# A later slot for the turned keys, gate sums in two short-form parts, and a last output half in quarters, in a hybrid decoder layer

## The diff under test

The keys are turned in half 5 (behind half of the slot's projections) and not in half 4, and VectorE weights them at the end of slot 2, behind that slot's scan, and not at its start. The gate's sums `g_acc` are split in a high part (ScalarE) and a low part (VectorE); two fp32r products for each half, behind the output products of the tiles 0 and 1, take the place of one float32 product for each half ahead of them. The second half of the last output tile is made in two quarters of 256 columns, each in a bank of its own, and its statistics are taken in three pieces. The root is refined with three instructions, not four, in the output norm and in the norm of each head.

```diff
-                if half == 4:
+                if half == 5:
                     for n in range(2):
                         pe.wait_ge(m_drained[n], m_count(n, i, F_MK))
                         if n == 0:
                             pe.wait_ge(conv_done, i * 2 + 1)
                         transposes(n, [m_k[:, cc * P:(cc + 1) * P] for cc in range(4 * n, 4 * n + 4)])
...
-            pe.wait_ge(g_acc_step, KT)
-            pe.wait_ge(y_staged, 2 * NH)
-            pe.wait_ge(dec_drained, 1)
-            for n in range(2):
-                t.matmul(gate_ps[n][:], ones[:], g_acc[:, halves(n)], start=True, stop=True).then_inc(gate_filled, 1)
...
+            def last_quarters():
+
+                n = NC - 1
+                for q in range(2):
+                    cols_q = slice(HALF + q * HALF // 2, HALF + (q + 1) * HALF // 2)
+                    for k in range(KT):
+                        y = [z[n % Y_BUFS][:, k] for z in (yH, yL)]
+                        ins = split_product(last_ps[q], y, (hH[:, k, cols_q], hL[:, k, cols_q]), k, KT)
+                    ins.then_inc(filled[1], 1)
...
                     for half in range(2):
                         out_product(n, half, k)
+            pe.wait_ge(g_accH_done, 2)
+            pe.wait_ge(g_accL_done, 1)
+            pe.wait_ge(y_staged, 2 * NH)
+            for n in range(2):
+                t.matmul(gate_ps[n][:], onesH[:], g_accH[:, halves(n)], start=True, stop=False)
+                t.matmul(gate_ps[n][:], onesH[:], g_accL[:, halves(n)], start=False, stop=True).then_inc(gate_filled, 1)
...
             act.wait_ge(yT_done, 2 * KT)
+            act.wait_ge(g_acc_step, KT)
+            a.activation(onesH[:], ones[:], ACT.Copy).then_inc(g_accH_done, 1)
+            a.activation(g_accH[:], g_acc[:], ACT.Copy).then_inc(g_accH_done, 1)
...
-                link(v.tensor_tensor(tmp, y, y, ALU.mult))
-                link(v.scalar_tensor_tensor(out=tmp, in0=var, scalar=EPS, in1=tmp, op0=ALU.add, op1=ALU.mult))
-                link(v.tensor_scalar(tmp, tmp, -0.5, 1.5, ALU.mult, ALU.add))
-                link(v.tensor_tensor(y, y, tmp, ALU.mult))
+                link(v.scalar_tensor_tensor(out=tmp, in0=var, scalar=EPS, in1=y, op0=ALU.add, op1=ALU.mult))
+                link(v.scalar_tensor_tensor(out=tmp, in0=tmp, scalar=-0.5, in1=y, op0=ALU.mult, op1=ALU.mult))
+                link(v.scalar_tensor_tensor(out=y, in0=tmp, scalar=1.5, in1=y, op0=ALU.add, op1=ALU.mult))
...
             def place2(i, s):
...
+                if s == 2:
+                    weighted_keys(i)
...
                     if s == 2:
-                        weighted_keys(i)
                         conv_bound(i, 1)
...
             w_out_low(7, 2 * KT)
+            dve.wait_ge(g_accH_done, 2)
+            v.tensor_tensor(g_accL[:], g_acc[:], g_accH[:], ALU.subtract).then_inc(g_accL_done, 1)
...
+                if last:
+                    pieces = [(slice(0, HALF), out_ps[n % 3][0][:], 0, 1),
+                              (slice(HALF, HALF + Q), last_ps[0], 1, 1), (slice(HALF + Q, D), last_ps[1], 1, 2)]
+                    whole = [halves(half) for half in range(2)]
```

More of the change, by code:

```diff
@@ L235, in build_kernel @@
         ones = sb("ones", [P, P])
-        stat_out = sb("stat_out", [P, 2, 2, 6])
+        stat_out = sb("stat_out", [P, 2, 3, 6])
         small = sb("small", [P, 48])
@@ L317, in build_kernel @@
         gate1, lng, lnb = at("gate1", [P, D]), at("lng", [P, D]), at("lnb", [P, D])
+        g_accH, g_accL = at("g_accH", [P, D], F32R), at("g_accL", [P, D], F32R)
+        onesH = at("onesH", [P, P], F32R)
         after.close()
@@ L368, in build_kernel @@
         yT_done, yH_done, yL_done, bc_in = sem("yT_done"), sem("yH_done"), sem("yL_done"), sem("broadcast_in")
+        g_accH_done, g_accL_done = sem("g_accH_done"), sem("g_accL_done")
         yH_first, yL_first, gate_filled = sem("yH_first"), sem("yL_first"), sem("gate_filled")
@@ L383, in build_kernel @@
         out_ps = [proj_ps, misc_ps[0:2], z_ps]
+        last_ps = [out_ps[(NC - 1) % 3][1][:, 0:HALF // 2], y_ps[:, 0:HALF // 2]]
         F_V, F_MK, F_MV, F_CHUNK, F_HN = 0, 1, 2, 3, 19
@@ L901, in _ @@
                     pe.wait_ge(drained[half], J_OUT + n - 2)
+                    if n == NC - 1 and half == 1:
+                        pe.wait_ge(gate_done, 2)
+                        last_quarters()
+                        continue
                     for k in range(KT):
@@ L1827, in norm_tile @@
                 dve.wait_ge(x_tile_in[q], r * 16 + 16)
[L1828 to L1835, removed]
+                Q = HALF // 2
@@ new lines, in norm_tile @@
+                if last:
+                    pieces = [(slice(0, HALF), out_ps[n % 3][0][:], 0, 1),
+                              (slice(HALF, HALF + Q), last_ps[0], 1, 1), (slice(HALF + Q, D), last_ps[1], 1, 2)]
+                    whole = [halves(half) for half in range(2)]
+                else:
+                    pieces = [(halves(half), out_ps[n % 3][half][:], half, 1) for half in range(2)]
+                    whole = [slice(0, D)]
+                for m, (h, ps, half, fills) in enumerate(pieces):
+                    dve.wait_ge(filled[half], J_OUT + n + fills)
+                    v.tensor_tensor(row[:, h], ps, gate1[:, h], ALU.mult).then_inc(drained[half], 1)
+                    if last:
+                        dve.wait_ge(drained[half], J_OUT + n + fills)
+                        link(v.scalar_tensor_tensor(out=row[:, h], in0=x_in[:, q, h], scalar=ALPHA, in1=row[:, h],
+                                                    op0=ALU.mult, op1=ALU.add))
+                        link.mark(v.bn_stats(stat_out[:, q, m], row[:, h]))
@@ L1836, in norm_tile @@
+                if not last:
+                    for half in range(2):
                         dve.wait_ge(drained[half], J_OUT + n + 1)
-                    link(v.scalar_tensor_tensor(out=row[:, h], in0=x_in[:, q, h], scalar=ALPHA, in1=row[:, h],
+                    link(v.scalar_tensor_tensor(out=row, in0=x_in[:, q], scalar=ALPHA, in1=row,
                                                 op0=ALU.mult, op1=ALU.add))
-                    for half in part:
-                        link.mark(v.bn_stats(stat_out[:, q, half], row[:, halves(half)]))
+                    for m in range(2):
+                        link.mark(v.bn_stats(stat_out[:, q, m], row[:, halves(m)]))
@@ L1841, in norm_tile @@
                 link.wait()
-                v.bn_aggr(small[:, c0:c0 + 2], stat_out[:, q].rearrange("p a b -> p (a b)")).then_inc(var_done, 1)
+                stats = stat_out[:, q, 0:len(pieces)].rearrange("p a b -> p (a b)")
+                v.bn_aggr(small[:, c0:c0 + 2], stats).then_inc(var_done, 1)
                 dve.wait_ge(var_done, NH + n + 1)
```

## What the kernel has to compute

```python
def hybrid_layer(x, c, ...):
    mod = jax.nn.silu(c) @ w_ada + b_ada
    shift, scale, gate = jnp.split(mod, 3, axis=-1)
    h = x * (1.0 + scale[:, None, :]) + shift[:, None, :]
    proj = h @ w_in + b_in          # split into the inputs of both branches and the merge gates
    y_sb = stick_breaking_attention(q, k, v)        # branch A: 8 heads x 64
    y_sb = (from_heads(y_sb) * jax.nn.silu(sb_z)) @ w_sb_proj
    qk = jax.nn.silu(causal_depthwise_conv(jnp.concatenate([ml_q, ml_k], -1), conv_w, conv_b))
    hm = mlstm_chunkwise(mq, mk, ml_v, i_pre, log_f)  # branch B: 4 heads x 128, weights times keys x values
    y_ml = (head_norm(hm, ml_norm_g) * jax.nn.sigmoid(ml_o) * jax.nn.silu(ml_z)) @ w_ml_proj
    y = (jax.nn.sigmoid(g_sb) * y_sb + jax.nn.sigmoid(g_ml) * y_ml) @ w_out
    return layer_norm(DEEPNORM_ALPHA * x + (1.0 + gate[:, None, :]) * y, ln_g, ln_b)
```

## The kernel as it stood

| what | value |
|---|---|
| time, median of three runs | 962.57 us (962.4 to 962.66) |
| the profiled execution's own time | 964.36 us |
| its span | 962.6 us |
| TensorE (PE) busy | 931.1 us, 97% |
| VectorE (DVE) busy | 616.4 us, 64% |
| ScalarE (ACT) busy | 440.4 us, 46% |
| GpSimd (POOL) busy | 165.5 us, 17% |
| granted TensorE clock | 0.996 |

### Its profile

How to read it: one execution, slowest core, us unless ns; L and a number is a source line. 1 busy time by engine, 2 the same in 40 slices (tenths; PEclk the granted TensorE clock), 3 DMA queues, 4 the chain that set the end, 5 groups by cost and what they waited for, 6 DMA issues and landing times.

```text
span 962.6 us, 12901 instructions
## 1 busy us (share of the span) xinstructions
PE 931.1 (97%) x4965; PEld 759.7 (79%) x4965; DVE 616.4 (64%) x1112; ACT 440.4 (46%) x717; POOL 165.5 (17%) x114
## 2 busy tenths in 40 slices
PE   2999999999999999999999999999999999999996
PEld 1677878888878888788888888888888888878885
DVE  4756886755976647976649967534653333345996
ACT  2454566553666544575544665425743222242100
POOL 1010232220223230322311322211100000001200
PEclk9999999999999999999999999999999999999999
DMA  9941211112201022111112111127612212215232
GB/s 228 291 99 48 67 35 39 35 36 67 77 23 45 23 55 78 43 45 34 33 44 89 33 35 34 43 55 237 211 45 67 53 46 53 88 44 186 91 129 87
DMA packets 99560, 73.95 MB, mean 77 GB/s; under 512 B 4616, under 2 KB 90760, under 8 KB 99500
## 3 DMA queue, kind: packets, MB, share of 16 engines
q1 hardware_dynamic: 94828, 58.44, 22.7%
q0 software_dynamic: 2368, 8.41, 2.6%
q10 hardware_dynamic: 2304, 6.29, 1.8%
HBM read 64.59 MB, written 8.40 MB: 76 GB/s over the span
## 4 chain that ended last, share of the span: by engine, by line
PE 89%; DVE 4%; ACT 2%; SPq 2%; DMA 2%; issue 1%; DVEq 0%; ACTq 0%
PE bank L639 44%; PE bank L619 10%; PE bank L617 10%; PE bank L618 10%; PE bank L758 4%; PE bank L746 3%; PE bank L733 2%; DMA a_raw<-in_w_ada 2%; PE bank L716 2%; DVE rem L1503 1%; PE bank L735 1%; PE bank L734 1%; SPq L457 1%; PE bank L781 1%; PE bank L783 1%
## 5 line engine op out<-in xcount | busy, mean ns | idle before, releaser
L639 PE MATMUL bank<-hH,wH 128*128 128x512 f32 x688 | 271.1, 394 | 0.6 <-DVE wL L1343 0.6
L639 PE MATMUL bank<-hL,wH 128*128 128x512 f32 x688 | 271.2, 394 | 0.0
L639 PE MATMUL bank<-hH,wL 128*128 128x512 f32 x688 | 271.1, 394 | 0.0
L577 POOL TENSOR_TENSOR ez<-ez,rem 128x512 f32<-128x512 f32 x72 | 134.5, 1881 | 396.8 <-DVE rem L1503 396.8
L1343 DVE SCALAR_TENSOR_TENSOR wL<-w_raw,wH 128x512 fp32r<-128x512 f32 x116 | 99.3, 860 | 109.2 <-ACT wH L920 107.9
L639 PEld LDWEIGHTS bank<-hH,wH 128*128 128x128 f32 x688 | 129.3, 188 | 30.3 <-DVE wL L1343 2.1
L639 PEld LDWEIGHTS bank<-hH,wL 128*128 128x128 f32 x688 | 129.3, 188 | 28.8 <-issue 2.9
L639 PEld LDWEIGHTS bank<-hL,wH 128*128 128x128 f32 x688 | 129.2, 188 | 28.8 <-issue 2.9
L1503 DVE TENSOR_TENSOR_SCAN rem<-rem,ones 128x512 f32<-128x512 f32 (+2 forms) x96 | 99.9, 1093 | 35.1 <-ACT rem L1020 35.1
L920 ACT ACTIVATE wH<-w_raw 128x512 fp32r<-128x512 f32 x116 | 72.5, 627 | 104.3 <-PE bank L619 71.1
L1008 ACT ACTIVATE ez<-bank 128x512 f32<-128x512 f32 x72 | 39.1, 596 | 101.1 <-PE bank L735 101.1
(11 more groups left out here) (241 smaller groups left out, 1499.6 us busy)
## 6 DMA issues: line engine op xcount, KB each, us to landing
w_raw<-in_w_in SPq DMA_DIRECT2D x104, 256.0 KB, 2.9
a_raw<-in_w_ada SPq DMA_DIRECT2D x16, 512.0 KB, 7.3
x_rows<-in_x SPq DMA_DIRECT2D x8, 512.0 KB, 6.4
raw<-in_w_ada POOLq DMA_DIRECT2D x8, 512.0 KB, 4.8
x_in<-in_x SPq DMA_DIRECT2D x8, 512.0 KB, 4.2
out_y<-res SPq DMA_DIRECT2D x7, 512.0 KB, 2.9
raw<-in_w_out SPq DMA_DIRECT2D x10, 256.0 KB, 4.5
m_w<-bm_scratch ACTq DMA_DIRECT2D x4, 512.0 KB, 3.5
```

The lines of the kernel that those rows point to most:

```text
L577: g.tensor_tensor(e, e, r, ALU.mult).then_inc(a_done[h], 1)
L639: ins = t.matmul(banks(number)[half][:], w, a, start=(r == 0), stop=(r == JOB_MM // 2 - 1))
```

## Timing with the edit

The kernel now needs 0.63% more time.

The changed kernel takes 968.41 us (median of 4 runs, 967.8 to 969.36) where the kernel before, run beside it, takes 962.49 us: a ratio of 1.0063 with a 95% interval of 1.0048 to 1.0078. It is slower by 5.9 us.

A forecast was written before the change was run, and what follows sets the result against it. TensorE was taken to bound the kernel; 962.6 + 5.2 (turned keys) - 0.6 (gate sums) - 0.6 (tail) = 966.6 us, range 961.5 to 970.5, slower by over 0.2% at 0.67.

The forecast's parts named there:

- every wait of TensorE: Whole kernel: TensorE is busy 931.1 of 962.6 us, so its stalls add to the time almost one for one.
- The place of VectorE's drains: Slot 2, first head: two 0.68 us drains end near 143.2 and 143.85; TensorE waits about 1.5 us, then 0.15.
- the case in which GpSimd holds them too: Weighting of the keys (L1583) on VectorE: if GpSimd also holds it, the time is about 4 us worse.
- the stretched split: VectorE, slot 2, ahead of the drains: split at 141.19, stretched to 1.72 us beside GpSimd, ends near 142.5.
- The gate's sums: TensorE, 862.99 to about 864.7 us: four short-form products take 0.93, saving 0.8; minus 0.6 after a possible wait.
- a wait for `hL`: At the gate sums: 0.2 us of the saving may return, as VectorE drains hL from 864.71 us on.
- The tail: After the last product: VectorE about 1.0 us less, root 0.19 less, 48 products of 256 columns 0.55 more; minus 0.6.
- the shorter root: In the tail: one step of four in the root falls away, saving 0.19 us.
- the term of the move: Turned keys, four heads: TensorE leaves the value transposes some 1.3 us later in each, about 5.2 us in all.

## Afterwards

### Why the prediction was nearly right, and where it was off

**The main cause.** The changed kernel is 5.9 us slower (968.41 against 962.49 us; 966.6, slower by 4.0, was forecast) because VectorE now weights the keys too late in its own list. It stands behind both scans and behind a weight split that takes 1.71 us beside GpSimd, so the two banks come free after TensorE wants them for the values: TensorE waits 1.66 us in each of four heads and 0.22 more for the second bank. With the move of the keys alone, put into the kernel before, the time was 968.70 us; with the move taken out of the changed kernel it was 961.72 us; and with the keys turned late on TensorE but weighted at the old place on VectorE it was 960.12 us.

**TensorE sets the time.** The prediction took every wait of TensorE to add to the time almost one for one. This held. The length of a head, measured on TensorE from the first turn of the values `next_v` in one head to that in the next, grew by 1.38 us (137.99 against 136.61), which is the sum of its parts: 0.39 of wait for the keys `m_k` gone, 1.66 and 0.22 new, and 0.11 saved in the head's norm.

**The place of VectorE's drains.** The prediction said that VectorE would begin the scans only 0.4 us earlier, as ScalarE's exp and log hold them, that the split would stretch to 1.7 us and that the drains would end about 1.5 us after TensorE's arrival. The timeline of the changed kernel shows each of these steps: the scans start at 137.32 us, 26.26 behind the first turn of `next_v` where it was 26.57 before (0.3 earlier), and had waited 0.27 for ScalarE, GpSimd begins its two products at 138.69, the split begins at 139.70 and takes 1.71, the weighting of the keys begins at 141.33, and the value transposes at 142.06, after a wait of 1.66.

TensorE was there at 142.06 - 1.66 = 140.40 us, 0.93 us ahead of the first drain's start. Each drain took 0.68 us, as before, so the case in which GpSimd holds them too, priced at 4 us more, did not come true. The wait came out at 1.66 + 0.22 us where 1.5 + 0.15 was forecast, and the move alone cost 6.0 us and not 5.2: a term a little too small.

**The split is what tips it.** The prediction named the stretched split as one of the things ahead of the drains, and it weighs most. With the weighting put ahead of the split, still behind the scans, TensorE was held up by only about 0.2 us at each bank, a head took 136.35 us (137.99 in the changed kernel) and the kernel 961.28 us. The split takes 0.69 us where GpSimd is idle, and here it shares its time with a product of GpSimd. The two products of GpSimd in this slot of the changed kernel, one by one:

```profile
138.69 2.17 POOL L581 TENSOR_TENSOR ez<-ez,rem 128x512 f32<-128x512 f32 x1 [9.21 <-DVE rem L1524]
...
140.82 1.71 POOL L581 TENSOR_TENSOR ez<-ez,rem 128x512 f32<-128x512 f32 x1
```

The Trainium skill, page "SBUF — State Buffer", section "🔬 SBUF: two separate sides", says that an operation of VectorE with two SBUF inputs and an operation of GpSimd that reads SBUF exclude each other for a whole instruction. By that rule, the trace agrees: the split, whose operands both lie in SBUF, starts at 139.70 us but ends at 141.41, 0.55 us after the first of GpSimd's two products (138.69 + 2.17 = 140.86). In the kernel before it also ended 0.55 us after it (142.91 and 142.36). And the weighting of the keys, which reads a PSUM bank and one small SBUF operand, kept its 0.68 us beside the second product.

**The gate's sums.** Forecast for making the sums from two short-form products each, later: 0.8 us saved, 0.2 of it lost to a wait for `hL`, the low part of the output weights. Measured: 1.72 us became 0.92. One larger gap in the first output products (starts at 871.68 and 872.18 us, then 872.51, where 0.23 us between two starts is usual) gives back 0.37 us. It is the wait that was forecast: VectorE's split of the two parts of `hL` that are needed next runs from 870.83 to 872.12 us. Before the change the float32 products of the sums stood in that time.

**The tail.** Forecast for making the last half in two quarters: 0.55 us more on TensorE, 1.0 less on VectorE, and 0.19 less from the shorter root, so 0.6 gained. Measured: products of 256 columns start 0.12 us apart, so 48 take 5.76 us for 24 x 0.227 = 5.44, 0.3 more; from the start of the last product to the end of the span passed 8.87 us before and 7.85 after, 1.0 less in all, where 1.2 was forecast. The two errors nearly cancel, which is luck. Gate and tail together shortened the stretch from the end of the merge to the end of the span from 99.6 to 98.4 us, 1.2 us, which was the forecast for the two.

**What the sum left out.** The root is refined in every head too, 0.11 us each, 0.4 in all; this was not counted. Against it the merge stage was 0.26 us longer in the traces of the kernels with the changed part behind the loop (166.40 us, from the first merge product of branch A, against 166.14); no run says why. And the parts do not quite add up: the move alone cost 6.0 us and the rest alone gained 1.0, which makes 5.0, where 5.9 were measured. Of the 1.9 us by which the forecast rise of 4.0 was too small, 0.8 thus lie in the term of the move, 0.2 in the rest, which gained 1.0 and not 1.2, and 0.9 in neither. With the keys turned early again but weighted late, and the rest of the change kept, the kernel took 967.67 us, 5.0 more than the kernel before: the two parts do add up there. Its heads are as long as those of the changed kernel (138.00 and 137.99 us at the full clock), so the other 0.7 to 0.9 us do not come from where TensorE turns the keys. The profiled execution of the changed kernel holds a loss that the traces of the parts do not, a fall of TensorE's clock in one head, told of below, worth 1.5 us. That execution was the slowest of four (969.36 us); without the fall it would have taken some 967.8 us by this estimate, as the fastest did. How much of such a loss the other executions hold isn't shown.

### What to carry to other kernels

When a step is moved to take away a wait of the busiest engine, follow the buffer to its next user and read, on the engine that drains it, what stands ahead in its fixed order: 1.6 us of wait were removed on TensorE, and 4 x (1.66 + 0.22) = 7.5 us came back at the next use of the same two banks, because VectorE's drain moved with them. The two sides need not move together: the late turn with the early drain was the fastest of all (960.12 us). A drain that another engine waits for belongs ahead of work with slack, above all ahead of an instruction that GpSimd stretches.

### What the runs showed of the hardware that was not expected

A wait of 1.66 us can be followed by a fall of TensorE's clock. In the third head of the profiled execution of the changed kernel the granted clock went from full (2.4 GHz) to half (1.2 GHz) about 1.4 us after TensorE had resumed, and stayed there for about 3.4 us. Windows of this trace (busy time of each engine, with the granted clock, PEclk, behind them):

```profile
core 0: us, PE busy (x) PEld busy (x) DVE busy (x) ACT busy (x) POOL busy (x), PEclk, DMA share, GB/s
416.00:418.00 2.00, 0.40 (x2) 0.00 (x0) 2.00 (x3) 0.00 (x0) 2.00 (x2) 1.00 0.00 0
418.00:419.00 1.00, 0.94 (x7) 0.77 (x8) 0.60 (x1) 0.00 (x0) 0.53 (x1) 1.00 0.34 54
419.00:420.00 1.00, 1.00 (x11) 0.83 (x11) 0.00 (x0) 0.00 (x0) 0.00 (x0) 0.74 0.71 208
420.00:421.00 1.00, 1.00 (x9) 0.78 (x6) 0.00 (x0) 0.26 (x1) 0.00 (x0) 0.50 0.00 0
421.00:422.00 1.00, 1.00 (x3) 0.81 (x3) 0.63 (x3) 1.00 (x3) 0.00 (x0) 0.50 0.00 0
422.00:423.00 1.00, 1.00 (x4) 0.73 (x4) 0.54 (x3) 1.00 (x3) 0.00 (x0) 0.56 0.00 0
423.00:424.00 1.00, 1.00 (x6) 0.84 (x5) 0.00 (x0) 0.97 (x2) 0.00 (x0) 1.00 0.00 0
```

TensorE's timeline in the same stretch:

```profile
418.06 1.25 PE L720 MATMUL bank<-ident,m_vraw 128*128 128x128 f32 x8 [1.66 <-DVE m_ktok L1604]
...
421.24 0.63 PE L643 MATMUL bank<-hL,wH 128*128 128x512 f32 x1
421.67 0.63 PE L643 MATMUL bank<-hH,wL 128*128 128x512 f32 x1
```

Products of 512 columns start 0.43 us apart there and 0.23 elsewhere. This head took 526.57 - 387.05 = 139.52 us, 1.53 more than the first. It happened in one of the four heads, and in none of the four in the trace of the kernel with the move alone (waits of 1.64 us) nor in the trace of the kernel with the keys turned early and weighted late (waits of 1.09 us), so such a wait does not force a fall. That the wait is the cause is argued from what stands ahead of the fall, not shown. One execution of the kernel with the move alone took 971.67 us at a mean granted clock of 0.993, where its other three took 968.26 to 968.88 us at 0.997 to 0.998, so a lower clock may have cost time there too; which stage it fell in isn't shown.
